# The forget-gate term of the attention scores: taken off TensorE, formed by GpSimd, subtracted by VectorE

**Trace summary.** One profiled execution on the slowest core, in us unless ns is written; L12 is line 12 of the kernel. 1 busy time (PEld: TensorE's weight loads), 2 busy tenths in 40 slices (PEclk: granted clock), 3 DMA queues, 4 the chain that ended last, 5 costly groups with the idle time before them and its releaser, 6 DMA issues.

```text
span 2611.0 us, 30825 instructions
## 1 busy us (share of the span) xinstructions
PE 2566.3 (98%) x11616; PEld 2128.8 (82%) x11616; DVE 1905.8 (73%) x1886; ACT 1231.3 (47%) x1441; POOL 22.7 (1%) x33
## 2 busy tenths in 40 slices
PE   4999999999999999999999999999999999999999
PEld 3888888888888888888888888888888888888887
DVE  6889999899888666665666666668787878754544
ACT  4554333334333466655655556644444443433333
POOL 0000000000000000110000000000000000000000
PEclk8999999999999999999999999999999999999999
DMA  9999999999998666445666666689898999667675
GB/s 374 354 334 347 331 348 338 338 351 336 351 339 298 174 195 186 137 137 182 197 197 197 198 197 197 191 286 356 311 350 310 353 311 351 211 209 225 209 226 172
DMA packets 351128, 698.77 MB, mean 268 GB/s; under 512 B 26338, under 2 KB 30724, under 8 KB 350724
## 3 DMA queue, kind: packets, MB, share of 16 engines
q1 hardware_dynamic: 350608, 696.69, 79.8%
q10 hardware_dynamic: 372, 0.12, 0.0%
HBM read 692.45 MB, written 4.19 MB: 267 GB/s over the span
## 4 chain that ended last, share of the span: by engine, by line
PE 97%; DVE 2%; DMA 1%; issue 0%; ACT 0%; SPq 0%; DVEq 0%; ACTq 0%
PE ps_acc L1178 31%; PE ps_acc L1180 31%; PE ps_acc L1189 31%; DVE acc L777 1%; DMA ada_first<-in_w_ada 1%; PE ps_t L1314 1%; PE ps_t L1268 1%; PE ps_c L1232 0%; PE ps_t L1306 0%; PE ps_t L1256 0%; PE ps_t L1265 0%; PE ps_t L1323 0%; PE ps_c L1276 0%; PE ps_t L1241 0%; PE ps_t L1243 0%
## 5 line engine op out<-in xcount | busy, mean ns | idle before, releaser
L549 ACT ACTIVATE w_hi<-land 128x1024 fp32r<-128x1024 f32 x896 | 949.4, 1061 | 1287.1 <-PE ps_acc L1180 1051.2
L753 DVE TENSOR_TENSOR w_lo<-land,w_hi 128x1024 fp32r<-128x1024 f32 x896 | 1093.4, 1222 | 590.7 <-ACT w_hi L549 589.6
L1178 PE MATMUL ps_acc<-w_hi,h_hi 128*128 128x512 f32 x3060 | 1198.0, 392 | 0.0
L1180 PE MATMUL ps_acc<-w_hi,h_lo 128*128 128x512 f32 x3060 | 1192.6, 390 | 0.0
L1189 PE MATMUL ps_acc<-w_lo,h_hi 128*128 128x512 f32 x3068 | 821.2, 390 | 1.6 <-DVE w_lo L753 1.6
L1189 PEld LDWEIGHTS ps_acc<-w_lo,h_hi 128*128 128x128 f32 x3068 | 575.5, 188 | 123.2 <-DVE w_lo L753 3.3
L1178 PEld LDWEIGHTS ps_acc<-w_hi,h_hi 128*128 128x128 f32 x3060 | 574.4, 188 | 118.9
L1180 PEld LDWEIGHTS ps_acc<-w_hi,h_lo 128*128 128x128 f32 x3060 | 574.9, 188 | 117.4
L777 DVE SCALAR_TENSOR_TENSOR acc<-ada_ring,cvec,acc 128x1024 f32<-128x1024 f32 x217 | 277.5, 1279 | 5.1 <-DMA ada_ring<-in_w_ada 4.7
L1062 DVE SCALAR_TENSOR_TENSOR racc<-res_land,cvec,racc 128x1024 f32<-128x1024 f32 x124 | 158.5, 1278 | 0.3 <-DMA res_land<-in_w_ada 0.2
L914 DVE TENSOR_TENSOR store<-ps_acc,store 128x1024 f32<-128x1024 f32 x89 | 108.5, 1219 | 12.3 <-PE ps_acc L1189 11.9
(11 more groups left out here) (206 smaller groups left out, 1027.8 us busy)
## 6 DMA issues: line engine op xcount, KB each, us to landing
land<-in_w_in SPq DMA_DIRECT2D x384, 512.0 KB, 4.9
land<-in_w_gate SPq DMA_DIRECT2D x256, 512.0 KB, 4.5
ada_ring<-in_w_ada SPq DMA_DIRECT2D x224, 512.0 KB, 6.0
res_land<-in_w_ada SPq DMA_DIRECT2D x128, 512.0 KB, 7.7
land<-in_w_out SPq DMA_DIRECT2D x128, 512.0 KB, 4.4
land<-in_w_br_attn SPq DMA_DIRECT2D x64, 512.0 KB, 4.0
land<-in_w_br_rnn SPq DMA_DIRECT2D x64, 512.0 KB, 5.8
ada_first<-in_w_ada SPq DMA_DIRECT2D x32, 512.0 KB, 11.6
```

The source lines that it names most:

```text
L549: act.activation(w_hi[:, n % PARTS], land[:, n % LAND], ACT.Copy).then_inc(hi_rdy, 1)
L753: dve.tensor_tensor(w_lo[:, n % PARTS], land[:, n % LAND], w_hi[:, n % PARTS].bitcast(F32), ALU.subtract).then_inc(split_done, 1)
L1178: pe.matmul(ps_acc[:, par, t], l_hi(kk, t), w_hi[:, n % PARTS, kk], start=first and kk == 0, stop=False)
L1180: ins = pe.matmul(ps_acc[:, par, t], l_lo(kk, t), w_hi[:, n % PARTS, kk], start=False, stop=False)
```

**Old kernel.**

| what | before |
|---|---|
| median of 3 runs | 2613.58 us |
| profiled execution, its time | 2612.81 us |
| its span | 2611.0 us |
| TensorE (PE) busy | 2566.3 us, 98% |
| VectorE (DVE) busy | 1905.8 us, 73% |
| ScalarE (ACT) busy | 1231.3 us, 47% |
| GpSimd (POOL) busy | 22.7 us, 1% |
| chain that ended last: PE | 97% |
| a 512 KB weight load, issue to landing | 4.9 us |

**Task.**

```python
F = jnp.cumsum(log_f, axis=-1)                   # per head, over the 256 positions
s = jnp.einsum('bhqd,bhkd->bhqk', q_blk, k) * scale
s = s + (F_q[..., :, None] - F[..., None, :])    # + F_t - F_s
s = jnp.where(q_pos[:, None] >= k_pos[None, :], s, jnp.float32(-1e30))
p = jax.nn.softmax(s, axis=-1)
```

**Change tried.** F (`ff`, 16 heads by 256) is written to a scratch tensor in device memory; for each head one transfer reads its row back onto all 128 partitions (`f_row`). Two TensorE transposes and a VectorE copy also put F with its positions on the partitions (`f_col`). For each head GpSimd makes F_s - F_t for the three score tiles in two instructions and subtracts the mask from the two diagonal tiles in a third (`f_diff`). VectorE subtracts `f_diff` from all three tiles, in place of the mask's addition to two. The products with `f_head`, their operands and the transfers and roundings that made them are gone. Core of the diff:

```diff
+FROW_AT = {}
+for h in range(HEADS):
+    FROW_AT.setdefault(N_F + 26 if h < 2 else N_HEAD + (h - 1) * 5 // 2 + 4, []).append(h)
...
             for h in range(HEADS):
-                if h >= 2:
-                    pool.wait_ge(scored, h - 1)
-                pool.tensor_scalar(f_head[:, h % 2], f_left[:], onehot[:, h:h + 1], None, ALU.mult
+                pool.wait_ge(f_row_in[h % 2], h // 2 * 16 + 16)
+                if h:
+                    pool.wait_ge(masked, h)
+                pool.tensor_scalar(f_diff[:, 0], f_row[:, h % 2, 0:P], f_col[:, 0, h:h + 1], None, ALU.subtract
                                    ).then_inc(fh_rdy, 1)
+                pool.tensor_scalar(f_diff[:, 1:3].rearrange("p a s -> p (a s)"), f_row[:, h % 2], f_col[:, 1, h:h + 1],
+                                   None, ALU.subtract).then_inc(fh_rdy, 1)
+                pool.wait_ge(fh_rdy, h * 3 + 2)
+                pool.tensor_tensor(f_diff[:, 0:3:2], f_diff[:, 0:3:2], mask[:].unsqueeze(1).to_broadcast([P, 2, P]),
+                                   ALU.subtract).then_inc(fh_rdy, 1)
...
+                if n == N_F + 22:
+                    sp_.wait_ge(f_sum, 1)
+                    sp_.dma_start(f_dram, ff[:]).then_inc(f_kept, 16)
+                for h in FROW_AT.get(n, []):
+                    if h >= 2:
+                        sp_.wait_ge(fh_rdy, (h - 1) * 3)
+                    else:
+                        sp_.wait_ge(f_kept, 16)
+                    sp_.dma_start(f_row[:, h % 2], f_dram[h:h + 1, :].to_broadcast([P, SEQ])).then_inc(f_row_in[h % 2], 16)
...
                     dve.wait_ge(scored, h + 1)
-                    st.did(dve.tensor_tensor(ps_s[:, 0:3:2], ps_s[:, 0:3:2],
-                                             mask[:].unsqueeze(1).to_broadcast([P, 2, P]), ALU.add))
+                    dve.wait_ge(fh_rdy, h * 3 + 3)
+                    st.did(dve.tensor_tensor(ps_s, ps_s, f_diff[:], ALU.subtract), masked, h + 1)
...
                 if step == "score":
-                    pe.wait_ge(fh_rdy, h + 1)
                     pe.wait_ge(qkt_rdy, h * 2 + 2)
                     if h:
                         pe.wait_ge(pr_rdy, h * 2)
-                    outs = [bank5[:, t * P:t * P + (t + 1) * P] for t in range(NT)]
                     for t in range(NT):
-                        pe.matmul(outs[t], f_head[:, h % 2, t * P:(t + 1) * P], f_right[:, 0:(t + 1) * P],
-                                  start=t == 0, stop=False, skip_group_check=True)
-                    for t in range(NT):
-                        ins = pe.matmul(outs[t], qkt[:, 0, t * P:(t + 1) * P], qkt[:, 1, 0:(t + 1) * P],
-                                        start=False, stop=True, skip_group_check=True)
+                        ins = pe.matmul(bank5[:, t * P:t * P + (t + 1) * P], qkt[:, 0, t * P:(t + 1) * P],
+                                        qkt[:, 1, 0:(t + 1) * P], start=True, stop=True)
...
+                if n == N_F + 19:
+                    pe.wait_ge(f_sum, 1)
+                    for t in range(NT):
+                        ins = pe.transpose(bank4[:, t * HEADS:(t + 1) * HEADS], ff[:, t * P:(t + 1) * P],
+                                           ident[0:HEADS, 0:HEADS])
+                    ins.then_inc(f_turned, 1)
```

More of the change, by code:

```diff
@@ L177 @@
 N_HEAD = max(N_RQK + 4, last_unit(FINAL["v", 3]) + 3)
-N_F_ROWS = N_F + 26
 HEAD_STEPS = ("turn", "score", "probs", "value", "y")
@@ L290, in build @@
         bf_col = at("bf_col", [16, 1], F32, region(32))
-        onehot = at("onehot", [64, HEADS], F32, region(64))
+        f_col = at("f_col", [P, NT, HEADS], F32, region(128))
         mx = at("mx", [P, NT], F32, region(32))
@@ L303, in build @@
         ff = at("ff", [HEADS, SEQ], F32, r_scr + 6 * K)
-        f_hi = at("f_hi", [HEADS, SEQ], F32R, r_scr + 7 * K)
-        f_rest = at("f_rest", [HEADS, 3, SEQ], F32, r_scr)
-        f_right_raw = at("f_right_raw", [64, SEQ], F32, r_scr + 10 * K)
         junk = at("junk", [P, P], F32, r_scr + 4 * K)
@@ L314, in build @@
         yt = at("yt", [P, NT, P], F32, r_scr + 7 * K)
-        f_left = at("f_left", [64, SEQ], F32, r_scr + 8 * K)
-        f_right = at("f_right", [64, SEQ], F32R, r_scr + 9 * K)
-        f_head = at("f_head", [64, 2, SEQ], F32R, r_scr + 10 * K)
+        f_row = at("f_row", [P, 2, SEQ], F32, r_scr + 8 * K)
+        f_diff = at("f_diff", [P, 3, P], F32, r_scr + 10 * K)
         gate = at("gate", [P, NT, CW], F32, r_scr)
@@ L358, in build @@
         x_in = [sem(f"x_in{t}") for t in range(NT)]
-        hot, silu_c = sem("hot"), sem("silu_c")
+        silu_c = sem("silu_c")
         consts, cols_t, cols_rdy = sem("consts"), sem("cols_t"), sem("cols_rdy")
@@ L368, in build @@
                                                       sem("f_done"), sem("f_shift"))
-        lf_in, lf_e, f_sum, f_rnd, f_low = sem("lf_in"), sem("lf_e"), sem("f_sum"), sem("f_rnd"), sem("f_low")
-        f_ones, f_rows, f_cols = sem("f_ones"), sem("f_rows"), sem("f_cols")
+        lf_in, lf_e, f_sum, f_kept = sem("lf_in"), sem("lf_e"), sem("f_sum"), sem("f_kept")
+        f_zero, f_turned, f_cols, f_row_in, masked = (sem("f_zero"), sem("f_turned"), sem("f_cols"),
+                                                      [sem(f"f_row_in{i}") for i in range(2)], sem("masked"))
         stat, stat_ms, stat_sq = sem("stat"), sem("stat_ms"), sem("stat_sq")
@@ L409, in build @@
         mt_ps = ps_t[:].rearrange("p a b c d -> p (a b) c d")
+        f_dram = nc.dram_tensor("f_dram", (HEADS, SEQ), F32).ap()
         block = ctx.enter_context(nc.Block())
@@ L422, in _ @@
                                base=0, pattern=[[-1, P]], channel_multiplier=1).then_inc(consts, 1)
[L424 to L428, removed]
-            pool.wait_ge(ada_used, ada_done(GROUPS * ADA_T - 1))
[L430 to L434, removed]
+            pool.wait_ge(ada_used, ada_done(GROUPS * ADA_T - 1))
+            pool.memset(wf_parts[:, :, 1].bitcast(F32), 0.0).then_inc(f_zero, 1)
             pool.wait_ge(f_cols, 1)
             for h in range(HEADS):
-                if h >= 2:
-                    pool.wait_ge(scored, h - 1)
-                pool.tensor_scalar(f_head[:, h % 2], f_left[:], onehot[:, h:h + 1], None, ALU.mult
+                pool.wait_ge(f_row_in[h % 2], h // 2 * 16 + 16)
+                if h:
+                    pool.wait_ge(masked, h)
+                pool.tensor_scalar(f_diff[:, 0], f_row[:, h % 2, 0:P], f_col[:, 0, h:h + 1], None, ALU.subtract
                                    ).then_inc(fh_rdy, 1)
+                pool.tensor_scalar(f_diff[:, 1:3].rearrange("p a s -> p (a s)"), f_row[:, h % 2], f_col[:, 1, h:h + 1],
[3 more added lines that the diff above has]
+                                   ALU.subtract).then_inc(fh_rdy, 1)
         @block.sync
@@ L690, in _ @@
                     act.activation(spt[:, 1], spt[:, 0], ACT.Exp, scale=-1.0).then_inc(sp_e, 1)
[L691 to L699, removed]
                 for jq, b, t in STATS_AT.get(n, []):
@@ L972, in f_step @@
                     dve.tensor_tensor_scan(ff[:], lt[:, 4], lt[:, 5], 0.0, ALU.mult, ALU.add).then_inc(f_sum, 1)
[L973 to L976, removed]
+                if off == 22:
+                    dve.wait_ge(f_turned, 1)
+                    dve.tensor_copy(f_col[:].rearrange("p t h -> p (t h)"), bank4[:, 0:NT * HEADS]).then_inc(f_cols, 1)
             def head_pre(h):
@@ L1237, in f_product @@
                 pe.wait_ge(wf_rdy, 1)
-                pe.wait_ge(f_ones, 3)
+                pe.wait_ge(f_zero, 1)
                 for k in range(KT):
@@ L1252, in head_step @@
                     else:
-                        pe.wait_ge(lf_in, 1)
+                        pe.wait_ge(f_cols, 1)
                     for s in range(2):
```

**Outcome.** About level: a run takes 0.35% less time than it did.

| what | before | after |
|---|---|---|
| median of 7 runs | 2613.41 us | 2604.14 us |
| lowest to highest | 2613.01 to 2613.79 us | 2603.53 to 2608.01 us |
| span of the profiled execution | 2611.0 us | 2601.9 us |
| TensorE (PE) busy | 2566.3 us | 2557.2 us |
| GpSimd (POOL) busy | 22.7 us | 40.1 us |

The ratio is 0.9965, with a 95% interval of 0.9956 to 0.9974: 9.3 us less. The forecast was 2607.3 us, in a range of 2605.3 to 2611.5 us.

The account below looks back on a forecast made before the run. TensorE was taken to bound the heads' stretch: 6.7 us off for the gate products, 0.4 us added for two transposes, so 6.3 us off, from 2613.58 to 2607.3 us, with a range of 2605.3 to 2611.5 us.

Parts of the forecast that it names:

- TensorE bounds the stretch: In the heads' 168 us TensorE is busy throughout; work removed there shortens the run equally, unless something new makes it wait.
- the gate products at 0.42 us per head: Two products removed per head on TensorE, from their start to the q times k start: 6.7 us over 16 heads.
- the small gap after the unit's last matmul would stay: On TensorE ahead of the score step: the gap stays, now ahead of the other products, so nothing is gained from it.
- the two transposes at 0.4 us: Added on TensorE between two units: two small transposes of F, priced by small products 0.22 us from start to start.
- the rest lies off TensorE's path: GpSimd's instructions, VectorE's longer step (3 us over all heads, against some 60 us idle) and row transfers should not delay TensorE.
- the estimated 2.5 to 3.5 us: GpSimd's time per head for three instructions over 384 and 256 columns, against VectorE score steps 9.7 us apart.
- the 0.6 us: VectorE's step per head grows from 0.424 us to about this, 3 us over all heads.
- GpSimd and VectorE would slow each other: In SBUF, making TensorE wait about 1 us per head: costs 16 us, ending near 2623 us; slower by over 0.2%: 0.11.

**Why the time fell, and why by more than forecast.**

The main cause: TensorE lost the two gate products of each head (64-row products that put F_t - F_s into the score bank) in a stretch where it never pauses, and with them the weight loads that were not hidden around and between them. From the last four products of the unit ahead to the first product behind the score step it took 2.18 us before and takes 1.56 us after. That is 0.62 us per head, 9.9 us in 16 heads, less 0.42 us for two new transposes: 9.5 us, of a measured 9.3 us. Leaving out the gate products alone took the kernel from 2613.63 to 2603.16 us.

- The forecast said that TensorE bounds the stretch, and that what it sheds comes off the run. This held: TensorE was busy for the whole stretch before and after, at a granted clock of 1.00, and the gain arrived in full.
- The forecast priced the gate products at 0.42 us per head, 6.7 us in all, from their start to the start of the q times k products. The distance was read correctly, but as the price of removing them it was too small: removing them saved 0.62 us per head. The step that failed is the sentence that the small gap after the unit's last matmul would stay, together with the silent assumption that the q times k products behind would keep their length. The gap (from the start of the unit's last four to the next product) went from 1.00 to 0.91 us, and the q times k products from 0.76 to 0.65 us. These two terms, put at nothing, make 0.20 us per head and 3.2 us in 16 heads, which is the difference between the forecast of 2607.3 us and the measured 2604.14 us.
- Both belonged to the height of the gate operands. With the same products widened from 64 to 128 rows by rows of zeros the kernel took 2607.89 us; the gap fell to 0.90 us, q times k to 0.66 us, and the gate products themselves from 0.42 to 0.23 us. Thus of the 0.62 us per head only 0.23 us was the price of two more products, and 0.39 us that of 64-row operands among 128-row ones. The two rivals moved nothing: with TensorE's wait for the gate operand moved away the kernel took 2614.4 us (ratio 1.0003), with q times k overwriting the bank 2613.13 us (ratio 0.9999).
- The sign was in the trace before. The load of the 64-row weights and the load of the q weights behind them started at the same instant as their products, 1120.84 and 1121.26 us, the first after 0.35 us without a load, while the load of the value step started 0.21 us ahead of its product. The forecast used only the matmuls' starts.
- The forecast put the two transposes at 0.4 us, and they cost 0.42 us, but this agreement is luck. Its estimate went by 0.22 us from start to start of small products, which in the trace before is the distance between rows of two products each (1122.02 and 1122.24 us). By that reading two transposes are 0.22 us, and 0.22 us is what they took. The other 0.20 us is the longer gap ahead of them (1.00 us) and the longer step of the product behind them (0.34 in place of 0.23 us), at 16 rows here: the same two terms that the forecast left out for the gate products.
- The forecast said that the rest lies off TensorE's path, and this held. GpSimd needed 2.27 us per head, under the estimated 2.5 to 3.5 us; VectorE's step took 0.559 us, near the 0.6 us; a row of F landed 3.6 us (median) after it was asked for. In the heads' stretch GpSimd waited for VectorE, and TensorE for neither.
- The forecast feared that GpSimd and VectorE would slow each other. This did not appear: VectorE's step that forms the low part of the weights took 1222 ns at the median in the heads' stretch before and 1219 ns after, at most 1227 ns.

The Trainium skill, in "TensorEngine Tiling (Array Packing)", section "Key Properties", says "Changing tiling mode (not just tile) drains the TensorE". The same page of the Trainium skill, in its section "Available Configurations", lists 64 rows as a mode of its own. The traces agree for a change of rows as far as the cost goes: 0.09 us on the way in and 0.11 us on the way out, and a score step 0.39 us shorter once all operands have 128 rows. That a drain is what costs it, no run here shows.

What stays open: why the two gate products close up from 0.42 to 0.23 us (their loads start ahead at 128 rows, but the runs do not separate this from the products' own length), and whether it is the rows of the weights or of the moving operand that count, as the two were widened together. The 0.2 us between the sum and the measured gain is far inside the interval, which spans 6.8 to 11.5 us; in the trace after, two score steps that are 0.09 us longer than the others make about as much.

**What to carry to other kernels.**

When an operation on the bounding engine is removed, take its price as the distance between its neighbours with and without it, and look at the weight loads too: here a load that started together with its product belonged to the price. Another place in the same trace may show the neighbours side by side. An operand of 64 rows amid 128-row products can be padded with zero rows. Here that alone brought 5.7 us, against 9.3 us for the whole change, without moving any work to another engine. Work that has a whole pipeline step of slack, like this mask and gate term on GpSimd, can be moved off the bounding engine: here no engine waited for it in the heads' stretch but the queue that fetches the next row.

**What the runs showed of the hardware.**

- The gate products with 128 rows were shorter in the stream than the same products with 64 rows: 0.23 us against 0.42 us for the pair, though one weight load took 188 ns against 184 ns.
- Weights of fewer columns brought no such gap. The products of the forget logits, with 128 rows and weights of 48 and 16 columns, enter at 0.90 us behind the same four products and follow each other at 0.12 us (timeline of the kernel before):

```profile
869.95 1.07 PE L1189 MATMUL ps_acc<-w_lo,h_hi 128*128 128x512 f32 x4
870.85 0.28 PE L1241 MATMUL ps_t<-h_hi,wf_parts 128*48 128x256 f32 x1
870.97 0.28 PE L1243 MATMUL ps_t<-h_lo,wf_parts 128*16 128x256 f32 x1
```

- On GpSimd the subtraction of two tensors of 128 by 256 took 740 ns, less than the 924 ns of the subtraction of a per-partition scalar on the same size (medians; spans on GpSimd are rough).
